# One start stream for two pairs of token tiles: each chunk's weights are prepared ahead of two slices of modulation and products

## The diff under test

The first stream now covers pairs 0 and 1. Its jobs are rk and rv of both pairs (8 banks); the gate of pair 0 comes behind it. `x` of pair 1 is loaded whole, ahead of the second chunk's weights, and pair 0 has its own copy `x0`. A chunk's weights are loaded and split ahead of its modulation sums. Pair 0's chunk c goes in front of pair 1's chunk c-1 on all engines. For these two pairs the sum of squares over features, which VectorE reduced, is done by TensorE on `sq`, half by half; pair 1's stands between the first two chunks of the stream. The early quarters of modulation (none in pair 0, one a point in pair 1) move to later pairs, two or three at a point. Some semaphores are used again, with their earlier counts added to the waits.

```diff
+    FIRST_PAIRS = 2
+    STREAMED = JOBS[1:5]
     PIECES = 8
-    BY_DVE = [i for i, job in enumerate(JOBS) if job[0] in ("rv", "mk")]
-    BY_ACT = [i for i in range(len(JOBS)) if i not in BY_DVE]
     BLOCK_OF = {"rk": 0, "rv": 1, "mk": 2, "mv": 3}
+
+    def jobs_of(p):
+        return JOBS if p >= FIRST_PAIRS else [job for job in JOBS if job not in STREAMED]
+
+    STREAM = [(p, job) for p in range(FIRST_PAIRS) for job in STREAMED]
+    ORDER = STREAM + [(p, job) for p in range(PAIRS) for job in jobs_of(p)]
+    ACT_READS = ([(p, ("rk", t)) for p in range(FIRST_PAIRS) for t in range(2)]
+                 + [(p, job) for p in range(PAIRS) for job in jobs_of(p) if job[0] not in ("rv", "mk")])
+    DVE_READS = ([(0, ("rv", 0)), (0, ("rv", 1)), (0, ("mk", 0)), (1, ("rv", 0)), (0, ("mk", 1)), (0, ("mk", 2)), (1, ("rv", 1)),
+                  (0, ("mk", 3))] + [(p, job) for p in range(1, PAIRS) for job in jobs_of(p) if job[0] in ("rv", "mk")])
+    STREAM_BANKS = [6, 4, 3, 1, 0, 2, 7, 5]
+    BANK_OF = dict(zip(ORDER, STREAM_BANKS + [(i + 3) % BANKS for i in range(len(ORDER) - len(STREAM))]))
+    BEFORE, held = {}, {}
+    for at in ORDER:
+        BEFORE[at], held[BANK_OF[at]] = held.get(BANK_OF[at]), at
+    QUARTERS_AT = [0] * POINTS + [1] * POINTS + [2, 3, 3, 3, 3, 3, 3, 2] * (PAIRS - 3)
+    H0_AT, H1_AT = (1, 2, 4, 6), (3, 5, 7, 8)
...
             load_x(0)
+            load_piece(0)
             load_modulation(0)
+            load_constants(first_loaded, (keep["ident"], "ident"), (b_ada, "b_ada"), (norm1, "norm1"))
             load_modulation(1)
-            load_constants(first_loaded, (keep["ident"], "ident"), (b_ada, "b_ada"), (norm1, "norm1"))
-            load_piece(0)
-            sp.dma_start(keep["wg_raw"][:, 1, :], a["w_gate"]).then_inc(wg_loaded, 16)
+            sp.dma_start(x[:, :, 0:PW], a["x_other"][1]).then_inc(x1_loaded, 16)
+            load_piece(1)
             load_modulation(2)
             load_constants(logit_loaded, (logit, "logit"))
-            load_piece(1)
             load_modulation(3)
+            load_piece(2)
             load_constants(const_loaded, (gbias, "gate_bias"), (dist, "dist"), (dmask, "dmask"), (count, "count"),
                            (keep["tdir"], "tile_dir"))
             load_modulation(4)
-            load_piece(2)
             load_modulation(5)
-            load_second(0)
+            load_piece(3)
             load_modulation(6)
-            load_piece(3)
             load_modulation(7)
-            load_second(1)
             load_piece(4)
-            load_second(2)
+            load_piece(5)
             sp.dma_start(rope[:, :, :, :], a["rope_other"][0]).then_inc(rope_loaded, 16)
-            load_piece(5)
-            load_second(3)
             sp.dma_start(state[:, :, :, :], a["st_ret"]).then_inc(s_loaded, 16)
+            sp.dma_start(keep["wg_raw"][:, 1, :], a["w_gate"]).then_inc(wg_loaded, 16)
+            sp.wait_ge(ssum_ready, 2 * FIRST_PAIRS)
+            sp.dma_start(rope1, a["rope_other"][1]).then_inc(rope1_loaded, 16)
...
+            def modulate_chunk(g, c):
+
+                src = x0 if g == 0 else x
+                if g < FIRST_PAIRS:
+                    act.wait_ge(scaled_chunk, (H0_AT, H1_AT)[g][c])
+                    act.wait_ge(gain_step, 2 * (c + 1))
+                else:
+                    act.wait_ge(xn_ready, g + 1 - FIRST_PAIRS)
+                for k in range(c * CK, (c + 1) * CK):
+                    last = act.activation(src[:, k, columns(g)], src[:, k, columns(g)], ACT.Identity, scale=keep["gain1"][:, k:k + 1],
                                           bias=keep["mod"][:, k:k + 1])
-                    if k % CK == CK - 1:
-                        last.then_inc(h_ready, 1)
-                        after(k // CK)
+                last.then_inc(h_ready, 1)
...
+            for c in range(CHUNKS):
+                split_weights(c)
+                modulate_chunk(0, c)
+                round_chunk(0, c)
+                if c == 0:
+                    square(1)
+                else:
+                    modulate_chunk(1, c - 1)
+                    round_second(c - 1)
+                if c == 2:
+                    logarithms()
+            modulate_chunk(1, CHUNKS - 1)
+            round_second(CHUNKS - 1)
+            decays()
+            act.wait_ge(h_lo, CHUNKS)
+            split_weights(4)
+            split_weights(5)
...
+
+                if g < FIRST_PAIRS:
+                    if g:
+                        pe.wait_ge(root_copied, g)
+                    for k in range(KT):
+                        if k % (KT // 2) == 0:
+                            pe.wait_ge(squared, 2 * g + k // (KT // 2) + 1)
+                        for c, (start, _) in enumerate(columns_of(PW)):
+                            last = pe.matmul(norm_col[:, c:c + 1], sq[:, k % (KT // 2), start:start + P], keep["ones"][:, 0:1],
+                                             start=(k == 0 and c == 0), stop=(k == KT - 1), skip_group_check=True)
+                        if k == KT // 2 - 1:
+                            last.then_inc(ssum_ready, 1)
+                    last.then_inc(ssum_ready, 1)
+                    return
...
+            def stream_chunk(p, c):
+
+                pe.wait_ge(w_lo, c + 1)
+                if p == 0:
+                    pe.wait_ge(h_lo, c + 1)
+                else:
+                    pe.wait_ge(h1_lo, c + 1)
+                    pe.wait_ge(root_copied, 2)
+                for k in range(c * CK, (c + 1) * CK):
+                    for job in STREAMED:
+                        if p == 0:
+                            left, at = hT, slice(job[1] * TH + 1, job[1] * TH + 1 + P)
+                        else:
+                            left, at = h1, slice(job[1] * P, (job[1] + 1) * P)
+                        last = product(pe, bank_at(p, job), 1, lambda b, _: left[:, b, k, at],
+                                       lambda b, _: w[0][:, BLOCK_OF[job[0]], b, k, :], first=(k == 0), final=(k == KT - 1))
+                        if k == KT - 1:
+                            last.then_inc(done, 1)
+
             sum_squares(0)
             spread_norms(0)
+            stream_chunk(0, 0)
+            sum_squares(1)
+            spread_norms(1)
+            for c in range(1, CHUNKS):
+                stream_chunk(0, c)
+                stream_chunk(1, c - 1)
+            stream_chunk(1, CHUNKS - 1)
+            retention_state(0)
...
-            sum_tiles(0)
-            sum_modulation(0)
-            average(0)
-            sum_modulation(1)
-            normalise(0)
             for c in range(CHUNKS):
+                split_weights(c)
+                sum_modulation(2 * c)
+                if c == 0:
+                    average(0)
+                sum_modulation(2 * c + 1)
+                finish_modulation(c)
+                if c == 0:
+                    copy_root(0)
+                normalise_chunk(0, c)
+                split_chunk(0, c)
+                if c == 1:
+                    average(1)
+                    copy_root(1)
                 if c:
-                    sum_modulation(2 * c)
+                    normalise_chunk(1, c - 1)
+                    split_second(c - 1)
                 if c == 2:
                     dve.wait_ge(lg_act, 3)
                     dve.tensor_scalar(keep["lg"][:, :], logit[:, :], 0.0, None, ALU.min).then_inc(lg_dve, 1)
                     dve.wait_ge(lg_dve, 1)
                     dve.tensor_tensor(keep["lg"][:, :], keep["lg"][:, :], lgabs[:, :], ALU.subtract).then_inc(lg_dve, 1)
-                if c:
-                    sum_modulation(2 * c + 1)
-                finish_modulation(c)
-                split_weights(c)
-                split_chunk(0, c)
-            sum_half(1, 0)
+            normalise_chunk(1, CHUNKS - 1)
+            split_second(CHUNKS - 1)
...
+                elif p == 1:
+                    for i in range(4):
+                        sum_quarters(POINTS * p + i)
+                    dve.wait_ge(k_ready, p)
+                    take_keys(0)
+                    take_keys(1)
+                    sum_tiles(2)
+                    gate_rows(1)
+                    take_keys(2)
+                    take_keys(3)
+                    average(2)
...
```

More of the change, by code:

```diff
@@ L267, in other_tokens @@
         first_loaded, wg_loaded, logit_loaded = m.sem("first_loaded"), m.sem("wg_loaded"), m.sem("logit_loaded")
-        half_loaded = [m.sem(f"half_loaded{i}") for i in range(2)]
+        x1_loaded, rope1_loaded = m.sem("x1_loaded"), m.sem("rope1_loaded")
+        root_copied, scaled_chunk, h1_hi, h1_lo = (m.sem(n) for n in ("root_copied", "scaled_chunk", "h1_hi", "h1_lo"))
         w_loaded = [m.sem(f"w_loaded{i}") for i in range(PIECES)]
@@ L291, in other_tokens, with number, bank_at, rkpre_of @@
         s_loaded, s_stored, s_step = m.sem("s_loaded"), m.sem("s_stored"), m.sem("s_step")
-        def job_number(p, i):
-            return len(JOBS) * p + i
```

(115 more changed lines are left out.)

287 lines of the change are left out of this document (149 added, 138 removed).

## The computation

```python
mod = (jax.nn.silu(cond) @ w_ada + b_ada)[:, None, :]
sh1, sc1, g1, sh2, sc2, g2 = jnp.split(mod, 6, axis=-1)
h = rms_norm(x, norm1_g) * (1 + sc1) + sh1
a, st = mixer(h, init, ...)          # proj = h @ w_in, two scans in two directions
x = x + g1 * a
h = rms_norm(x, norm2_g) * (1 + sc2) + sh2
x = x + g2 * (jnp.square(jax.nn.relu(h @ w_ff1)) @ w_ff2)
```

## Baseline

| what | number |
|---|---|
| runs, device us | 930.71 (918.46 to 947.46) |
| profiled execution: its own time, span of its slowest core | 925.96, 923.5 us |
| spans of the 8 cores | 908.1 to 923.5 us |
| TensorE busy over the span | 839.9 us (91%) |
| VectorE, ScalarE busy over the span | 578.8 (63%), 372.6 us (40%) |
| TensorE busy in 0 to 20, 20 to 25, 25 to 30 us | 0.07, 2.79, 0.00 us |
| TensorE busy in 30 to 120 us | 71.60 us |
| TensorE busy in 120 to 220 us | 100.00 us |
| granted clock in 50 to 60, 60 to 70, 100 to 120 us | 0.67, 0.83, 0.74 |
| DMA share in 30 to 60, 60 to 70, 70 to 80 us | 0.96 to 1.00, 0.91, 0.44 |
| Square of half a group on ScalarE (line 509) | 1069 ns |
| one quarter of modulation, from issue to landing | 2.2 us |

### Profiler output for the unedited kernel

How to read it: one execution, slowest core, us unless ns; L and a number is a source line. 1 busy time by engine, 2 the same in 40 slices (tenths; PEclk the granted TensorE clock), 3 DMA queues, 4 the chain that set the end, 5 groups by cost and what they waited for, 6 DMA issues and landing times. The chain is left out here.

```text
span 923.5 us, 13412 instructions; the slowest of 8 cores (908.1 to 923.5 us)
## 1 busy us (share of the span) xinstructions
PE 839.9 (91%) x5198; PEld 755.6 (82%) x5198; DVE 578.8 (63%) x1214; ACT 372.6 (40%) x637; POOL 21.0 (2%) x28
## 2 busy tenths in 40 slices
PE   0677799999999999999887989999699999999995
PEld 0557689898988889897576877878599999999995
DVE  4769646564656646478666785675556798734341
ACT  1553632343332433425742343443435655533330
POOL 1000000000000000000000000000000000000000
PEclk9979799999999999999989997999889999999997
DMA  8993322314141232242858622340545666455421
GB/s 229 304 310 110 98 81 75 116 58 133 58 136 49 82 103 79 96 128 88 251 153 215 212 69 69 95 149 16 180 148 171 217 228 206 141 179 155 151 83 52
DMA packets 60702, 126.34 MB, mean 137 GB/s; under 512 B 8216, under 2 KB 33432, under 8 KB 60000
## 3 DMA queue, kind: packets, MB, share of 16 engines
q1 hardware_dynamic: 60416, 125.38, 44.2%
q10 hardware_dynamic: 224, 0.12, 0.0%
HBM read 115.17 MB, written 10.17 MB: 136 GB/s over the span
## 5 line engine op out<-in xcount | busy, mean ns | idle before, releaser
L135 PE MATMUL oth_acc<-oth_w,oth_hT 128*128 128x512 f32 x336 | 135.2, 402 | 3.4 <-DVE oth_w L895 3.4
L136 PE MATMUL oth_acc<-oth_w,oth_hT 128*128 128x512 f32 x336 | 134.4, 400 | 0.0
L137 PE MATMUL oth_acc<-oth_w,oth_hT 128*128 128x512 f32 x336 | 134.3, 400 | 0.0
L135 PEld LDWEIGHTS oth_acc<-oth_w,oth_hT 128*128 128x128 f32 x336 | 64.7, 193 | 18.1 <-issue 3.0
L135 PE MATMUL mlp_acc<-mlp_fT,mlp_w 128*128 128x294 f32 x256 | 77.0, 301 | 0.0
L137 PEld LDWEIGHTS oth_acc<-oth_w,oth_hT 128*128 128x128 f32 x336 | 64.3, 191 | 15.4
L136 PE MATMUL mlp_acc<-mlp_hT,mlp_w 128*128 128x296 f32 x256 | 76.8, 300 | 0.0
L135 PE MATMUL mlp_acc<-mlp_hT,mlp_w 128*128 128x296 f32 x256 | 76.8, 300 | 0.0
L137 PE MATMUL mlp_acc<-mlp_hT,mlp_w 128*128 128x296 f32 x256 | 76.4, 299 | 0.0
L136 PEld LDWEIGHTS oth_acc<-oth_w,oth_hT 128*128 128x128 f32 x336 | 64.7, 193 | 14.2
L136 PE MATMUL mlp_acc<-mlp_fT,mlp_w 128*128 128x294 f32 x256 | 76.3, 298 | 0.0
(11 more groups left out here) (312 smaller groups left out, 1970.3 us busy)
## 6 DMA issues: line engine op xcount, KB each, us to landing
first_raw<-in_w_ff SPq DMA_DIRECT2D x32, 512.0 KB, 3.9
mlp_raw<-in_w_ff SPq DMA_DIRECT2D x32, 512.0 KB, 3.7
oth_ada<-in_w_ada SPq DMA_DIRECT2D x96, 128.0 KB, 2.2
own_w_raw<-in_w_heads SPq DMA_DIRECT2D x24, 512.0 KB, 4.3
oth_stage<-in_w_ada SPq DMA_DIRECT2D x8, 1024.0 KB, 13.4
x<-in_x_other SPq DMA_DIRECT2D x6, 1040.0 KB, 7.6
oth_w_raw<-in_w_in SPq DMA_DIRECT2D x8, 512.0 KB, 14.1
oth_w_raw<-in_w_in SPq DMA_DIRECT2D x4, 1024.0 KB
```

Source lines behind the costliest of these rows:

```text
L135: pe.matmul(acc, left(1, k), right(0, k), start=(first and k == 0), stop=False)
L136: pe.matmul(acc, left(0, k), right(1, k), start=False, stop=False)
L137: last = pe.matmul(acc, left(0, k), right(0, k), start=False, stop=(final and k == n - 1))
```

## On the chip

Slower: a run takes 6.1% more time than it did.

The changed kernel takes 972.51 us (971.82 to 975.45, 4 runs) against 924.59 us of the kernel before, run beside it (4 runs): ratio 1.0613, 95% interval 1.0553 to 1.0672. It is slower, and outside the range given, 918 to 954 us. The profiled execution took 971.82 us; its cores' spans are 941.0 to 969.9 us.

A forecast was written before the change was run, and what follows sets the result against it. The start was taken as bound by loads and VectorE work, TensorE full from 120 us, so only shifts before pair 2 count: 5 us later plus 1 for quarters, 930.7 + 6 is 937; predicted 936 us, range 918 to 954.

The forecast's parts named there:

- the first products start near 30.5 us: At the start: first products still need the second modulation slice, so begin near 30.5 us instead of 32.3, gaining 2 us.
- the second chunk of 256 features (chunk 1) starts near 46 us: In the first stream: pair 1's sum (about 6 us), Square, root and spread delay chunk 1 to 46 us from 40.5.
- a chunk takes 15 to 19 us: In the first stream: VectorE's steps wait in turn for ScalarE; chunk 2 near 61 us, chunk 3 near 80.
- behind the stream VectorE has caught up, pair 1 is 22 us shorter, its norm for pair 2 is late by 2 or 3 us: After the stream's end near 99 us: 5 us idle and low clock vanish, pair 1 22 us shorter, norm 2-3 late.
- pair 2 starts near 168 us, 5 us later: At the end of the start phase: all gains and losses summed put pair 2 near 168 us instead of 163.2.
- the wait for a third quarter at a point is mostly hidden and costs 1 us: Where three quarters share two buffers: VectorE waits some 2 us for the third, mostly hidden, 1 us added.
- The rival named: In the stream: VectorE's steps overlap, 11 us a chunk; pair 2 near 148 us, kernel about 916; no separate chance given.

## Review

### Why the prediction was wrong

The kernel was predicted at 936 us, within 2% of the kernel before; it took 972.5 us, 6.1% more (1.0553 to 1.0672). The main cause is that the start became longer: on core 7 pair 2 begins at 187.8 instead of 159.8 us, 28.0 us later. Runs that have the change part by part split this. With the quarters of modulation moved alone pair 2 began at 156.1 us; with the doubled stream on top, VectorE still reducing the squares, at 172.6, 16.5 us later; with the sum of squares given to TensorE too, half by half, at 187.8, another 15.2 us. The third loss is behind pair 2: three quarters of modulation at a point through two buffers made pairs 2 to 5 15.7 us longer and, alone in the kernel before, the kernel 1.2% slower (1.0087 to 1.0147).

The whole times go the same way: 920.9 us before and, measured beside it, 930.5 with the quarters moved and 949.1 with the doubled stream; the full change took 972.5 us beside 924.6. The rise to 972.5 us holds the lowered clock of some cores. On cores whose mean clock was 0.95 or more the mean spans are 911.7, 920.8, 936.2 and 950.3 us, so the three parts cost 9.1, 15.4 and 14.1 us. The 14.1 us compare two occasions, between which the mean span of the kernel before differs by 3.1 us (911.7 and 914.8). No single part is the whole cause, and no part paid. Of the 15.4 us of the doubled stream about 4 came back when VectorE's and ScalarE's steps for a chunk were reordered so that they wait less for each other; what makes up the rest was not separated. Where no core is named below, the times are core 5's.

- **Forecast: the first products start near 30.5 us, a gain of 2 us. This failed.** They started at 37.1 us, against 32.3 before. The two half sums took 5.25 and 5.28 us, both at half pace, and the first could not begin until 16.9 us, when TensorE's own first wait (for the small constants) ended. The forecast had no term for this first sum. With the reduction back on VectorE and three matmuls instead of 24 the first products came 7.0 us earlier.
- **Forecast: the second chunk of 256 features (chunk 1) starts near 46 us. This failed, and it is the costliest step.** It started at 63.5 us. The forecast put between chunk 0 and chunk 1 only the sum's matmuls (6 us), a Square in their middle (1.1) and a root and spread (2). The matmuls took 8.0 us (2.73 and 5.28) and the gap between them 1.2: the forecast's full pace (0.75 us for six records, read from the spread's row, another shape; 0.68 measured here) held for the first half only. But 9.3 us passed from the end of the sum to chunk 1, 8.0 of them TensorE waiting for the root. What was left out is who stands behind the sum: ScalarE waited 12.0 and 10.7 us for the half sums (22.7 us together) with the rounding of the weights behind it in its queue, and VectorE, whose work in a chunk begins with those weights, waited 17.0 and 13.8 us. So VectorE began the 10 us of its work for chunk 1 at 50.7 us, while TensorE was already in its second half sum, and the mean from which the root is taken stood behind that work. The sum's matmuls are not the bulk of these waits: of the 10.7 us TensorE spent some 8 on chunk 0's products, which stood ahead of the half sum in its own queue. Rounding the weights between the two Squares, with TensorE's 24 matmuls left where they were, brought chunk 1 forward by 7 us and the mean span by 6.3 us. The Trainium skill, page "Trainium Architecture — The Big Picture", section "What this means for kernel authors", calls the engines independent processors that a semaphore alone makes wait. The trace agrees, with an addition: some 9 of the 17.0 us were paid by an engine that needed nothing from TensorE's sum, since with the rounding moved VectorE began on the weights at 16.0 instead of 25.2 us; the rest of the 17.0 is their load and their rounding.
- **Forecast: a chunk takes 15 to 19 us. This held.** Chunks 2 and 3 came at 79.1 and 96.9 us, 15.5 and 17.8 us apart from the ones ahead; forecast were 61 and 80, so the whole forecast is shifted by the 17 us of chunk 1. TensorE's idle time there was 3.2 and 5.0 us (forecast 4 and 7). The reason, that VectorE and ScalarE wait in turn, held too: of 17.8 us VectorE stood some 7.5 waiting for ScalarE, and with the two hand-overs reordered the distance fell to 14.8 us.
- **Forecast: behind the stream VectorE has caught up, pair 1 is 22 us shorter, its norm for pair 2 is late by 2 or 3 us. This held in part.** From 100 to 120 us the granted clock was 1.00 instead of 0.74. But pair 1 took 38.5 us where it had taken 54.3, 15.8 us less, with TensorE standing 6.5 us for VectorE's reduction of pair 2's squares. The stand is in the kernel with the sums back on VectorE too (7.3 us on core 7), so the sums are not what makes it; no run removed it.
- **Forecast: pair 2 starts near 168 us, 5 us later. This failed by the shift of chunk 1:** 185.9 us on that core, 22.7 us later than before.
- **Forecast: the wait for a third quarter at a point is mostly hidden and costs 1 us. This failed.** The wait was seen rightly (some 2 us for the third quarter; the longest was 2.4 us in the kernel with this part alone), its total was not: 44.3 us of VectorE's waiting in place of 7.1. It made pairs 2 to 5 15.7 us longer, and with pair 2 starting 3.7 us earlier the own tokens began 12.0 us later; the kernel took 9.6 us more.
- **The rival named, that VectorE's steps overlap and TensorE never idles (916 us), is refuted.** Even with the sums on VectorE and with VectorE's and ScalarE's work for a chunk reordered so that they wait less for each other, pair 2 started at 164.7 us, behind the 159.8 of the kernel before and the 156.1 of the kernel before with the same quarters. A doubled stream gives TensorE more to do per chunk, but each chunk also asks VectorE and ScalarE for a second slice, in turn.

On core 7 the loss adds up: 28.0 us at pair 2 and 15.4 us in pairs 2 to 5, less 4.9 us behind them, are 38.6 us (38.5 by the rounded terms). The medians differ by 47.9 us; the remaining 9.3 us go with the slowest core, one of two that were granted only 0.80 of the clock from 120 to 260 us. Whether the change brings that about stays open: all four of its runs have pairs of cores with a mean clock of 0.928 to 0.943, but six of seven runs of the kernel before on another chip have such pairs too (0.904 to 0.945).

### What to carry to other kernels

When a sum moves to an engine with idle time, follow what waits for its result, and then what stands behind the waiter in its own queue: here a sum of 24 matmuls held up weights that had nothing to do with it, twice, and more by its place in TensorE's queue (behind a wait for constants, then behind 8 us of products) than by its matmuls. Where the load has landed, put work that depends on it alone ahead of a wait for another engine: here that gave 6.3 us. More products per chunk don't pay while other engines set the chunk's pace: the doubled stream cost 15.4 us with no sum moved. And two buffers serve two pieces at a point: with three, VectorE waited 1.4 us on average in 32 waits and 2.4 at most, for loads of 2.2 us, so count pieces at a point against buffers, not pieces in total.

### What the runs showed of the hardware

- A matmul with one moving column and a 128x128 float32 stationary operand, two records each, is paid by its weight load (in 0 to 30 us on core 5 TensorE's weight loads were busy 10.39 us and its matmuls 10.53): 24 records took 2.73 us right behind products, at a granted clock of 1.00, and 5.28 us at 0.50, 114 and 220 ns a record.
- The full pace was lost here behind 2.73 us of such small matmuls and a wait of 1.22 us: the granted clock was 1.00 up to 48 us and 0.50 from 49 us, and the next 24 took 5.28 us. The Trainium skill, page "TensorE: Matmul & The Clock Gate", section "What's actually happening", gives two states, 1.2 and 2.4 GHz; the ratio of 5.28 to 2.73 is 1.93, so the trace agrees with two levels in these stretches.
- Over 120 to 260 us all eight cores of the kernel before were granted 1.00 with TensorE busy throughout; in the changed kernel, busy 125.5 to 132.6 of 140 us, six had 0.94 to 0.98 and cores 2 and 3 had 0.80. Core 2 had 0.81 in each stretch of 20 us but one (0.71). What lowers a pair was not found.
